# Whole matrices of single experts as pieces of the weight ring of a two-layer DeltaNet / dilated-attention / mixture-of-experts kernel

## The chip, the cores and the metric

The kernel runs on one core of a Trainium2 chip. The metric is the device time of one execution in microseconds (us), as the median of several runs. All weights and activations are float32 and start in HBM.

## The reference

One sequence of 512 tokens with 1024 features passes through two layers. Layer 0 mixes tokens with a gated DeltaNet, layer 1 with a dilated attention in three groups. Behind each of them stands the same feed-forward part, a hierarchical mixture of experts, and then an embedding gate. The change touches only the experts, so this is the part to see (`rms_norm`, the two token mixers and the embedding are left out):

```python
def hierarchical_moe(xn, w_rg, b_rg, w_re, b_re, w1, w3, w2):
    ...                       # 4 groups of 8 experts: each token picks a group, and 2 experts in it
    return grouped_expert_mlp(xt, eid, wts, w1, w3, w2).reshape(b, s, d)

def block_mlp(args):          # in grouped_expert_mlp, for the tokens xb of expert e
    xb, e = args
    hdn = jax.nn.silu(xb @ w1[e]) * (xb @ w3[e])
    return hdn @ w2[e]
```

There are 32 experts in each layer. `w1[e]` and `w3[e]` are 1024 x 512, `w2[e]` is 512 x 1024: each of these matrices is 2 MB, so the experts of both layers are 192 matrices, 402 MB of the 481 MB that the kernel moves.

## The kernel before

**The experts in pairs.** Each layer handles its 32 experts as 16 pairs. A pass of a pair has 64 slots for tokens of either expert, which stand beside each other in the columns of TensorE: the even expert's matmuls write partitions 0 to 63 of a PSUM bank, the odd expert's partitions 64 to 127. `expert_up` (its matmuls are line 1905) multiplies the gathered tokens with w1 or w3, `expert_down` (line 1929) the hidden rows with w2, and `spread` (line 1893) returns the weighted results of the pair before to the rows of the tokens.

**Pieces and slots.** The weights of a pair arrive in six pieces of 2 MB, numbered m = 0 to 5: two each of w1, w3 and w2. A piece holds, for both experts of the pair, half of the rows of one matrix: on each of the 128 partitions 8 KB of the even and 8 KB of the odd expert. Pieces go in turn through ten slots of 16 KB on each partition (`piece_slot`): piece n of the layer, counted through all pairs (n = 6 x pair + m, 96 in all), lies in slot n mod 10, and is loaded when piece n - 10 has been used.

**What sets the order.** SyncE (its queue is SPq) issues all loads of pieces from line 2103, strictly in order of n. Ahead of each it waits until the slot's last piece has been used, by the counts in `ended` and `s.frees`. Before the change these are, for m = 0 to 5: `half0`, `h1`, `half2`, `h3`, `half4` and `yps`, each raised by the last matmul that reads that piece, so every slot comes free on its own. TensorE in turn waits for each piece by `arrived`, directly ahead of the first matmul that reads it. In `pair`, TensorE's order is: up of w1 from piece 0, up from piece 1, a quarter of `spread` of the last pair, up of w3 from piece 2, a quarter of spread, up from piece 3, a quarter of spread, half of the next pair's token transposes (`turn_rows`, line 1808, which waits for the gather), the transposes of the hidden rows (line 1914), the last quarter of spread, the second half of `turn_rows`, and down from pieces 4 and 5. In the first pair of a layer there is nothing to spread.

**The gather.** For each pair GpSimd gathers the tokens' rows from HBM into `xg` by an indirect DMA (line 1795), on a DMA queue of its own. It is issued when VectorE has the pair's `index`, early in the pair before, and TensorE needs it in that pair's `turn_rows`.

**The ends of a layer.** Before the experts begin, pieces 0 to 5 and 8, 9 are already loaded during the token mixer (`prefetch_experts`, `prefetch_second`, `load_at_start`). Piece 7 is issued when the normed rows are stored, piece 6 when the first gather has landed, and piece 10 is the first that waits for an `ended` of this layer. Behind the last pair SyncE loads the embedding's inputs and weights (lines 2389 to 2393), and in layer 0 then the weights of the attention (line 78 and others).

```python
def ended(s, n):
    i, m = n // PIECES, n % PIECES
    return s.frees[m], (i + 1) * (2 if m == PIECES - 1 else 1)
```

Of the kernel before, what the change touches and what calls it, by code (L numbers as in the profile page):

```python
# [26 lines left out]
DC = D // P  # L27
HALF = 512
# [11 lines left out]
FC = FF // P  # L40
SLOTS = 64
# [25 lines left out]
class Ring:  # L67
# [44 lines left out]
def piece_slot(q, m):  # L112

    return (PIECES * q + m) % SLOTS_IN_RING, (PIECES * q + m) // SLOTS_IN_RING
# [14 lines left out]
def load_expert_pair(k, layer, pair, load):  # L129

    for m, (w, chunks) in enumerate(((k.w1, DC), (k.w3, DC), (k.w2, FC))):
        src = w[layer].rearrange("(q e) (p c) n -> q p e (c n)", e=2, c=chunks)
        for half in range(2):
            load(2 * m + half,
                 src[bass.ds(pair, 1), :, :, half * 2048:(half + 1) * 2048].rearrange("q p e x -> (q p) e x"))


def of_both(memory):

    return memory.rearrange("p (e x) -> p e x", e=2)  # L140


def prefetch_experts(sp, k, layer, slots=range(RING)):

    def load(m, src):
        if m in slots:
            k.R.load(sp, m, of_both(slot_memory(k, m)), src)

    load_expert_pair(k, layer, 0, load)


def load_at_start(sp, k, layer, m):

    def load(piece, src):
        if piece == m:
            sp.dma_start(of_both(slot_memory(k, m)), src).then_inc(k.R.landed[m], 16)

    load_expert_pair(k, layer, 0, load)


def prefetch_second(sp, k, layer, m, dead):


    def load(piece, src):
        if piece == m:
            sp.dma_start(of_both(slot_memory(k, piece_slot(1, m)[0])), src).then_inc(k.landed_more[m], 16)

    sp.wait_ge(*dead)
    load_expert_pair(k, layer, 1, load)
# [1553 lines left out]

def expert_semaphores(k, tag):
    s = Net()
    (s.slots, s.shift, s.ids, s.weighed, s.held, s.index, s.weight, s.weight_now, s.xg, s.xturned, s.xT, s.half0, s.half2,
     s.half4, s.h1, s.h3, s.silu, s.hidden, s.hidden_turned, s.hT, s.yps, s.high, s.low, s.Sb,
     s.spread, s.added, s.fetching) = (
         k.sem(f"{tag}_{name}") for name in
         ("slots", "shift", "ids", "weighed", "held", "index", "weight", "weight_now", "xg", "xturned", "xT", "half0", "half2",  # L1730
          "half4", "h1", "h3", "silu", "hidden", "hidden_turned", "hT", "yps", "high", "low", "Sb",
          "spread", "added", "fetching"))
    return s

# [161 lines left out]

def expert_up(pe, k, m, half, memory, out, done, arrived):

    if arrived:
        arrived(2 * m + half)  # L1900
    w = memory(2 * m + half).rearrange("p (e c n) -> p e c n", e=2, c=DC // 2)
    for c in range(DC // 2):
        at = half * DC // 2 + c
        for e in range(2):
            last = pe.matmul(out[e * SLOTS:(e + 1) * SLOTS, :], k.xT[:, at, e * SLOTS:(e + 1) * SLOTS], w[:, e, c, :],  # L1905
                             start=(at == 0), stop=(at == DC - 1))
    last.then_inc(done, 1)


def expert_turn(pe, k, s, i):  # L1910
# [7 lines left out]
def expert_down(pe, k, s, i, memory, arrived, alone=False):  # L1918
    pe.wait_ge(s.hT, i + 1)
    if not alone:  # L1920
        wait(pe, s.low, 2 * i)
    for c in range(FC):
        slot = 4 + c // 2
        if arrived and c % 2 == 0:
            arrived(slot)
        w = memory(slot).rearrange("p (e c n) -> p e c n", e=2, c=2)
        for n in range(2):
            for e in range(2):
                last = pe.matmul(k.bank[2 + n][e * SLOTS:(e + 1) * SLOTS, :], k.hT[:, c, e * SLOTS:(e + 1) * SLOTS],  # L1929
                                 w[:, e, c % 2, n * HALF:(n + 1) * HALF], start=(c == 0), stop=(c == FC - 1),  # L1930
                                 skip_group_check=True)
            if c == FC - 1:
                last.then_inc(s.yps, 1)
        if c == 1:
            last.then_inc(s.half4, 1)


def expert_scalar(act, k, s, i, alone=False):
# [21 lines left out]
def experts_tensor(pe, k, s, r, layer):  # L1960

    R = k.R
    landed = landed_counts(k, layer)

    def pair(j, q, first=False, last=False):

        i = TURN * j + q
        memory = lambda m: slot_memory(k, piece_slot(q, m)[0])

        def arrived(m):  # L1970
            slot, time = piece_slot(q, m)
            sem, base = landed[slot]
            pe.wait_ge(sem, j * (16 * TURN * PIECES // SLOTS_IN_RING) + (base + 16 * (time + 1)))

        if not (last or first):
            identify_tokens(pe, k, s, i + 1, i + 1)
            identify_weights(pe, k, s, i + 1, i + 1)
        pe.wait_ge(s.xT, 2 * i + 1)
        expert_up(pe, k, 0, 0, memory, k.bank[0], s.half0, arrived)
        pe.wait_ge(s.xT, 2 * i + 2)  # L1980
        expert_up(pe, k, 0, 1, memory, k.bank[0], s.h1, arrived)
        if first:
            identify_tokens(pe, k, s, i + 1, i + 1)
            identify_weights(pe, k, s, i + 1, i + 1)
        if first:
            pe.wait_ge(r.extra, 1)
        else:
            spread(pe, k, s, i - 1, (0, 1))
        expert_up(pe, k, 1, 0, memory, k.bank[1], s.half2, arrived)
        if not first:  # L1990
            spread(pe, k, s, i - 1, (2, 3))
        expert_up(pe, k, 1, 1, memory, k.bank[1], s.h3, arrived)
        if not first:
            spread(pe, k, s, i - 1, (4, 5))
        if not last:
            turn_rows(pe, k, s, i + 1, 0)
        expert_turn(pe, k, s, i)
        if not first:
            spread(pe, k, s, i - 1, (6, 7))
        if not last:  # L2000
            turn_rows(pe, k, s, i + 1, 1)
        expert_down(pe, k, s, i, memory, arrived)

    pe.wait_ge(r.places, 1)
    identify_tokens(pe, k, s, 0, 0)
    first_half(pe, k, r, (3,))
    pe.wait_ge(r.parts, 1)
    identify_weights(pe, k, s, 0, 0)
    turn_rows(pe, k, s, 0, 0)
    turn_rows(pe, k, s, 0, 1)  # L2010
    pe.wait_ge(r.kept, 3)
    turns = PAIRS // TURN
    for q in range(TURN):
# [65 lines left out]
def ended(s, n):  # L2079

    i, m = n // PIECES, n % PIECES
    return s.frees[m], (i + 1) * (2 if m == PIECES - 1 else 1)


def experts_loads(sp, k, s, r, layer):
# [3 lines left out]
    def load_of(j, q, pieces=range(PIECES)):  # L2089
        def load(m, src):  # L2090
            if m not in pieces:
                return
            slot = piece_slot(q, m)[0]
            n = PIECES * q + m
            if j is not None and n >= SLOTS_IN_RING:
                sem, count = ended(s, n - SLOTS_IN_RING)
                sp.wait_ge(sem, j * (TURN * (2 if sem is s.yps else 1)) + count)
            elif j is not None:
                sem, count = ended(s, TURN * PIECES + n - SLOTS_IN_RING)
                sp.wait_ge(sem, (j - 1) * (TURN * (2 if sem is s.yps else 1)) + count)  # L2100
            elif n >= SLOTS_IN_RING:
                sp.wait_ge(*ended(s, n - SLOTS_IN_RING))
            sp.dma_start(of_both(slot_memory(k, slot)), src).then_inc(landed[slot], 16)  # L2103
        return load

    store_rows(sp, k, r, layer)
# [37 lines left out]
def more_tensor(pe, k, s, i, pair):  # L2144
# [4 lines left out]
    pe.wait_ge(s.landed, (i + 1) * (16 * RING))  # L2149
    pe.wait_ge(s.xT, 2 * i + 2)  # L2150
    memory = lambda m: slot_memory(k, m)
    expert_up(pe, k, 0, 0, memory, k.bank[0], s.half0, None)
    expert_up(pe, k, 0, 1, memory, k.bank[0], s.h1, None)
    expert_up(pe, k, 1, 0, memory, k.bank[1], s.half2, None)
    expert_up(pe, k, 1, 1, memory, k.bank[1], s.h3, None)
    expert_turn(pe, k, s, i)
    expert_down(pe, k, s, i, memory, None, alone=True)
# [157 lines left out]
def feed_forward(k, layer, following):  # L2315
# [3 lines left out]
    m = more_semaphores(k, layer)  # L2319
    e = embed_semaphores(k, layer)  # L2320
    a = norm_semaphores(k, "ahead") if layer == 0 else None
    s.frees = (s.half0, s.h1, s.half2, s.h3, s.half4, s.yps)
    settled = [(s.added, 8 * (PAIRS - 1) + 2 * (t + 1)) for t in range(NT)]
    by_scalar, by_vector = (0, 1, 2), (3,)
    with nc_block(k) as block:
# [52 lines left out]
        @block.sync  # L2378
        def _(sp):
            def more(slot, src):  # L2380
                sp.dma_start(of_both(slot_memory(k, slot)), src).then_inc(m.landed, 16)

            load_at_start(sp, k, layer, 1 if layer == 0 else 3)
            for dst, src in embedded(k, layer, 0):
# [359 lines left out]
```

## Time and profile before

| what | value |
|---|---|
| median of 3 runs | 1817.9 us (1817.21 to 1818.48) |
| the profiled execution's own time | 1808.5 us |
| its span, first to last instruction | 1806.7 us |
| TensorE busy | 1719.9 us, 95% of the span |
| VectorE, ScalarE, GpSimd busy | 38%, 25%, 6% |
| moved by DMA | 481.06 MB, 266 GB/s over the span |
| DMA queue of SyncE | 104896 packets, 471.64 MB |
| loads of expert matrices (`ring<-in_w`) | 192 of 2048 KB |
| granted TensorE clock, mean | 0.991 |

TensorE appears as PE (matmuls) and PEld (its weight loads), VectorE as DVE, ScalarE as ACT, GpSimd as POOL. A busy TensorE is not a TensorE at its peak, as the ends of matmuls are modelled. Layer 0's experts run from about 449 to 901 us, layer 1's from about 1278 to 1731 us, and these two stretches are alike to within a microsecond in every step read below.

### The profile page before, as it was taken

What the parts mean: (1) busy time and instruction counts of PE and PEld (TensorE: products, weight loads), DVE (VectorE), ACT (ScalarE), POOL (GpSimd) and SP (SyncE); (2) the same over time, 40 slices, a digit from 0 to 9 for tenths busy, and PEclk for the clock granted to TensorE, in tenths of its full rate; (3) what the DMA queues carried; (4) which work ended last, traced back from release to release, by engine and by line L of the source; (5) the groups of instructions that cost most, each with busy time, mean ns of one, the idle gap of its engine ahead of it and who ended that gap; (6) DMA issues with size and microseconds to landing.
All of it is one profiled execution on the core that took longest, in us unless ns stands there. A gap on an engine that the chain in (4) does not pass through costs nothing. (4 is left out here: it accounts for less than half of the span.)

```text
span 1806.7 us, 19800 instructions
## 1 busy us (share of the span) xinstructions
PE 1719.9 (95%) x7340; PEld 829.7 (46%) x7340; DVE 683.8 (38%) x1342; ACT 443.2 (25%) x666; POOL 114.1 (6%) x174
## 2 busy tenths in 40 slices
PE   7999999997999999998998999998899999989898
PEld 4555566643334434333355565564343443433343
DVE  5666444414234334232332113356233433423241
ACT  5555133312011011010124606543101101101020
POOL 0034700000000000000000000000000000000000
PEclk9999999998999999999999999999999999999999
DMA  8122232275999999999971020036899999999941
GB/s 277 50 80 67 84 82 71 82 291 215 408 420 420 420 420 420 421 421 421 413 266 47 1 102 0 1 140 248 348 421 420 421 420 420 421 421 422 421 180 47
DMA packets 109577, 481.06 MB, mean 266 GB/s; under 512 B 22208, under 2 KB 39360, under 8 KB 58304
## 3 DMA queue, kind: packets, MB, share of 16 engines
q1 hardware_dynamic: 104896, 471.64, 65.1%
q0 software_dynamic: 4608, 8.40, 1.3%
q8 instruction: 52, 0.85, 0.2%
q14 instruction: 21, 0.17, 0.0%
HBM read 476.33 MB, written 12.06 MB: 270 GB/s over the span
## 5 line engine op out<-in xcount | busy, mean ns | idle before, releaser
L1905 PE MATMUL bank<-ring,xT 128*64 128x512 f32 x2048 | 463.5, 598 | 30.4 <-DMA ring<-in_w 30.0
L1905 PEld LDWEIGHTS bank<-ring,xT 128*64 128x64 f32 x2048 | 142.5, 137 | 295.7 <-issue 274.9
L1857 DVE TENSOR_TENSOR H<-H,bank 128x512 f32<-128x512 f32 x240 | 154.0, 683 | 311.6 <-PE bank L1893 311.6
L1929 PE MATMUL bank<-ring,sg 128*64 128x512 f32 x1024 | 228.3, 598 | 0.0
L1929 PEld LDWEIGHTS bank<-ring,sg 128*64 128x64 f32 x1024 | 70.7, 137 | 134.2 <-issue 126.2
L639 PE MATMUL bank<-ring,ring 128*128 128x512 f32 x256 | 127.5, 607 | 0.0
L624 PE MATMUL bank<-ring,ring 128*128 128x512 f32 x256 | 112.9, 593 | 0.0
L2273 PE MATMUL bank<-ring,ring 128*128 128x512 f32 x256 | 110.5, 592 | 0.0
L1847 DVE SCALAR_TENSOR_TENSOR low<-bank,weight_now,high 128x512 fp32r<-128x512 f32 x64 | 48.0, 751 | 159.0 <-ACT high L1951 155.7
L1945 ACT ACTIVATE sg<-bank 128x512 f32<-128x512 f32 x32 | 19.1, 597 | 360.7 <-PE bank L1914 360.7
L1893 PE MATMUL bank<-high,Sb 128*128 128x512 f32 x240 | 106.8, 445 | 0.0
L1951 ACT ACTIVATE high<-bank,weight_now 128x512 fp32r<-128x512 f32 x64 | 44.0, 687 | 228.1 <-PE bank L1929 227.9
L1893 PE MATMUL bank<-low,Sb 128*128 128x512 f32 x240 | 95.1, 396 | 0.0
L1337 PE MATMUL bank<-ring,ring 128*128 128x512 f32 x192 | 86.8, 592 | 0.0
L1795 POOL DMA_INDIRECT xg<-rows,index x32 | 31.9, 996 | 813.0 <-DVE index L1779 732.3
L1893 PEld LDWEIGHTS bank<-high,Sb 128*128 128x128 f32 x240 | 45.3, 189 | 79.1 <-issue 73.0
L1943 ACT ACTIVATE sg<-bank 128x512 f32<-128x512 f32 x32 | 19.1, 598 | 241.8 <-PE bank L1905 241.8
L2273 PEld LDWEIGHTS bank<-ring,ring 128*128 128x128 f32 x256 | 48.3, 190 | 59.3 <-issue 59.3
L624 PEld LDWEIGHTS bank<-ring,ring 128*128 128x128 f32 x256 | 47.3, 190 | 53.9 <-issue 53.5
L1823 DVE TENSOR_TENSOR sg<-sg,bank 128x512 f32<-128x512 f32 x32 | 22.0, 687 | 101.3 <-PE bank L1905 101.3
L649 PE MATMUL bank<-ring,ring 128*128 128x512 f32 x128 | 57.3, 594 | 0.0
L815 DVE SCALAR_TENSOR_TENSOR ring<-bank,conv_w,ring 128x511 f32<-128x511 f32 (+2 forms) x72 | 53.9, 748 | 2.5
(326 smaller groups left out, 1930.7 us busy)
## 6 DMA issues: line engine op xcount, KB each, us to landing
ring<-in_w SPq DMA_DIRECT2D x192, 2048.0 KB, 31.4
ring<-in_w_heads SPq DMA_DIRECT2D x16, 1024.0 KB, 5.2
ring<-in_w_ple_gate SPq DMA_DIRECT2D x4, 2048.0 KB, 28.7
ring<-in_w_kv SPq DMA_DIRECT2D x3, 2048.0 KB, 21.4
ring<-in_b_w_q SPq DMA_DIRECT2D x3, 2048.0 KB, 20.8
inverses<-ring SPq DMA_DIRECT2D x16, 256.0 KB, 4.0
ring<-in_a_w_out SPq DMA_DIRECT2D x2, 2048.0 KB, 8.0
ring<-inverses SPq DMA_DIRECT2D x16, 256.0 KB, 3.1
```

The costliest lines, as they stand in the source:

```text
L624: m = pe.matmul(bank[j][:, :], w[:, c, j, :], k.xnT[:, c, :], start=(c == 0), stop=(c == DC - 1))
L639: m = pe.matmul(bank[j][:, :], w[:, c, j, :], k.xnT[:, c, :], start=(c == 0), stop=(c == DC - 1))
L649: yield pe.matmul(bank[OUT_BANKS[u]][:, :], k.oT[:, c, t * P:(t + 1) * P], w[:, c, :], start=(c == 0), stop=(c == HEADS - 1), skip_group_c ...
L815: ins = dve.scalar_tensor_tensor(out[:, n:], x[:, 0:SEQ - n], tap(CONV - 1 - n), out[:, n:], ALU.mult, ALU.add)
L1337: last = pe.matmul(bank_of(n)[:, :], w[:, c, :], k.xhT[:, c, :], start=(c == 0), stop=(c == DC - 1))
L1847: dve.scalar_tensor_tensor(low, k.bank[2 + n][:, :], k.weight_now[:, 0:1], high, ALU.mult, ALU.subtract).then_inc(s.low, 1)
L1857: dve.tensor_tensor(out, out, k.bank[6 + j % 2][:, :], ALU.add).then_inc(s.added, 1)
L1893: last = pe.matmul(k.bank[6 + j % 2][:, :], k.Sb[:, t * P:(t + 1) * P], part, start=(m == 0), stop=(m == 1))
L1905: last = pe.matmul(out[e * SLOTS:(e + 1) * SLOTS, :], k.xT[:, at, e * SLOTS:(e + 1) * SLOTS], w[:, e, c, :], start=(at == 0), stop=(at == ...
L1929: last = pe.matmul(k.bank[2 + n][e * SLOTS:(e + 1) * SLOTS, :], k.hT[:, c, e * SLOTS:(e + 1) * SLOTS], w[:, e, c % 2, n * HALF:(n + 1) * H ...
L1951: act.activation(parts_of(k, n)[0], k.bank[2 + n][:, :], ACT.Copy, scale=k.weight_now[:, 0:1]).then_inc(s.high, 1)
L2273: last = pe.matmul(k.bank[j % 2][:, :], k.xnT[:, c, t * P:(t + 1) * P], w[:, c, :], start=(c == 0), stop=(c == DC - 1))
```

## The change

A piece now holds the whole matrix of one expert, one row of 16 KB on each partition: piece 2m is the even expert's, 2m + 1 the odd one's (m = 0, 1, 2 for w1, w3, w2). The source of each load is thereby one unbroken 2 MB of HBM. The number of pieces, their size, the slots and the order of loads stay. As each half of the up product, and each chunk of the down product, reads both experts, TensorE waits for both pieces of a matrix ahead of its first matmul, and both slots of a matrix come free together, behind its last matmul. The semaphores `half0`, `half2` and `half4` are gone. The matmuls, their shapes and their order stay as they are.

```diff
 def load_expert_pair(k, layer, pair, load):
     for m, (w, chunks) in enumerate(((k.w1, DC), (k.w3, DC), (k.w2, FC))):
-        src = w[layer].rearrange("(q e) (p c) n -> q p e (c n)", e=2, c=chunks)
-        for half in range(2):
-            load(2 * m + half,
-                 src[bass.ds(pair, 1), :, :, half * 2048:(half + 1) * 2048].rearrange("q p e x -> (q p) e x"))
+        src = w[layer].rearrange("(q e) (p c) n -> q e p (c n)", e=2, c=chunks)
+        for e in range(2):
+            load(2 * m + e, src[bass.ds(pair, 1), e].rearrange("q p x -> (q p) x"))
...
 def expert_up(pe, k, m, half, memory, out, done, arrived):
-    if arrived:
-        arrived(2 * m + half)
-    w = memory(2 * m + half).rearrange("p (e c n) -> p e c n", e=2, c=DC // 2)
+    if arrived and half == 0:
+        arrived(2 * m)
+        arrived(2 * m + 1)
+    w = [memory(2 * m + e).rearrange("p (c n) -> p c n", c=DC) for e in range(2)]
     for c in range(DC // 2):
         at = half * DC // 2 + c
         for e in range(2):
-            last = pe.matmul(..., w[:, e, c, :],
+            last = pe.matmul(..., w[e][:, at, :],
                              start=(at == 0), stop=(at == DC - 1))
-    last.then_inc(done, 1)
+    if done:
+        last.then_inc(done, 1)
...
 def expert_down(pe, k, s, i, memory, arrived, alone=False):
+    if arrived:
+        arrived(4)
+        arrived(5)
+    w = [memory(4 + e).rearrange("p (c n) -> p c n", c=FC) for e in range(2)]
     for c in range(FC):
-        slot = 4 + c // 2
-        if arrived and c % 2 == 0:
-            arrived(slot)
-        w = memory(slot).rearrange("p (e c n) -> p e c n", e=2, c=2)
...
-        if c == 1:
-            last.then_inc(s.half4, 1)
...
 def ended(s, n):
     i, m = n // PIECES, n % PIECES
-    return s.frees[m], (i + 1) * (2 if m == PIECES - 1 else 1)
+    return s.frees[m], (i + 1) * (2 if m >= PIECES - 2 else 1)
...
-    s.frees = (s.half0, s.h1, s.half2, s.h3, s.half4, s.yps)
+    s.frees = (s.h1, s.h1, s.h3, s.h3, s.yps, s.yps)
```

The other edits drop `of_both` from the destinations of the loads and pass `None` for the semaphores that are gone.

## Rows read from the trace of the kernel before

**Rows 1.** The page: busy engines, the span in 40 slices of 45 us
```profile
PE 1719.9 (95%) x7340; PEld 829.7 (46%) x7340; DVE 683.8 (38%) x1342; ACT 443.2 (25%) x666; POOL 114.1 (6%) x174
GB/s 277 50 80 67 84 82 71 82 291 215 408 420 420 420 420 420 421 421 421 413 266 47 1 102 0 1 140 248 348 421 420 421 420 420 421 421 422 421 180 47
```

**Rows 2.** Windows: stretch, length, busy time by engine, PEclk, DMA share, GB/s
```profile
1280.00:1290.00 10.00, 10.00 (x56) 3.50 (x53) 0.56 (x5) 0.60 (x1) 0.99 (x1) 1.00 0.96 378
1410.00:1470.00 60.00, 60.00 (x300) 24.10 (x297) 21.21 (x45) 6.05 (x10) 1.98 (x2) 1.00 1.01 421
1650.00:1700.00 50.00, 45.17 (x216) 19.22 (x218) 16.77 (x34) 3.17 (x5) 0.99 (x1) 1.00 1.01 422
```

**Rows 3.** Timeline of TensorE, two undisturbed pairs: start, us, what
```profile
1361.23 7.09 PE L1905 MATMUL bank<-ring,xT 128*64 128x512 f32 x32
1388.39 7.09 PE L1905 MATMUL bank<-ring,xT 128*64 128x512 f32 x32
```

**Rows 4.** Timeline, layer 1's last pair, with its waits
```profile
1707.19 3.65 PE L1905 MATMUL bank<-ring,xT 128*64 128x512 f32 x16 [1.31 <-DMA ring<-in_w]
1712.08 3.65 PE L1905 MATMUL bank<-ring,xT 128*64 128x512 f32 x16
1717.05 3.65 PE L1905 MATMUL bank<-ring,xT 128*64 128x512 f32 x16 [0.19 <-DMA ring<-in_w]
1723.42 7.26 PE L1929 MATMUL bank<-ring,sg 128*64 128x512 f32 x32
1727.03 0.20 PEld L1929 LDWEIGHTS bank<-ring,sg 128*64 128x64 f32 x4 [0.84 <-DMA ring<-in_w]
1730.61 3.70 PE L1540 MATMUL bank<-ring 128*128 128x512 f32 x8
```

**Rows 5.** Timeline of TensorE, layer 1's first pair
```profile
1286.26 7.09 PE L1905 MATMUL bank<-ring,xT 128*64 128x512 f32 x32
1296.47 1.12 PE L1808 MATMUL bank<-consts,xg 128*128 128x128 f32 x4 [3.12 <-DMA xg<-rows,index]
1306.88 7.09 PE L1905 MATMUL bank<-ring,xT 128*64 128x512 f32 x32
```

**Rows 6.** Issues of line 2103 at 1282.6, 1286.1, 1303.3 and 1306.7 us
```profile
L2103 SPq DMA_DIRECT2D ring<-in_w x1: 368/368/368, 1282.6 to 1282.6; - x1
DMA to landing us min/median/max: 7.6/7.6/7.6
...
L2103 SPq DMA_DIRECT2D ring<-in_w x1: 368/368/368, 1286.1 to 1286.1; - x1
DMA to landing us min/median/max: 10.7/10.7/10.7
...
L2103 SPq DMA_DIRECT2D ring<-in_w x1: 367/367/367, 1303.3 to 1303.3; - x1
DMA to landing us min/median/max: 8.4/8.4/8.4
...
L2103 SPq DMA_DIRECT2D ring<-in_w x1: 368/368/368, 1306.7 to 1306.7; - x1
```

**Rows 7.** Windows in which only rows of 8 KB arrive, then only of 2 KB
```profile
1230.00:1240.00 10.00, 10.00 (x37) 5.63 (x38) 3.68 (x6) 2.48 (x4) 0.00 (x0) 1.00 1.01 427
396.00:403.00 7.00, 7.00 (x18) 3.05 (x17) 1.52 (x3) 0.00 (x0) 0.00 (x0) 1.00 1.01 427
898.00:912.00 14.00, 14.00 (x49) 6.90 (x46) 6.66 (x11) 6.31 (x10) 0.00 (x0) 1.00 1.05 386
```

**Rows 8.** The chain of waits: the gathers of layer 1's first two pairs
```profile
1272.34 4.14 DMA xg<-rows,index
1287.63 8.80 DMA xg<-rows,index
```

**Rows 9.** Timeline: the third gather, and the transposes of its rows
```profile
1309.47 0.99 POOL L1795 DMA_INDIRECT xg<-rows,index  x1 [20.86 <-DVE index L1779]
1324.35 0.60 PE L1808 MATMUL bank<-consts,xg 128*128 128x128 f32 x4
```

**Rows 10.** All loads of line 2103: waits behind them, issue to landing
```profile
  PE bank L1905: 30.0, 35
DMA to landing us min/median/max: 7.5/32.6/40.3
```

**Rows 11.** SyncE's timeline at the end of layer 1
```profile
1706.16 4.62 SPq L2391 DMA_DIRECT2D ring<-in_w_ple_gate  x1
1710.83 15.03 SPq L2393 DMA_DIRECT2D ring<-in_w_ple_gate  x1
```

More of the change, by code:

```diff
@@ L131, in load_expert_pair @@
     for m, (w, chunks) in enumerate(((k.w1, DC), (k.w3, DC), (k.w2, FC))):
-        src = w[layer].rearrange("(q e) (p c) n -> q p e (c n)", e=2, c=chunks)
-        for half in range(2):
-            load(2 * m + half,
-                 src[bass.ds(pair, 1), :, :, half * 2048:(half + 1) * 2048].rearrange("q p e x -> (q p) e x"))
-def of_both(memory):
-    return memory.rearrange("p (e x) -> p e x", e=2)
+        src = w[layer].rearrange("(q e) (p c) n -> q e p (c n)", e=2, c=chunks)
+        for e in range(2):
+            load(2 * m + e, src[bass.ds(pair, 1), e].rearrange("q p x -> (q p) x"))
 def prefetch_experts(sp, k, layer, slots=range(RING)):
@@ L146, in load @@
         if m in slots:
-            k.R.load(sp, m, of_both(slot_memory(k, m)), src)
+            k.R.load(sp, m, slot_memory(k, m), src)
     load_expert_pair(k, layer, 0, load)
@@ L155, in load @@
         if piece == m:
-            sp.dma_start(of_both(slot_memory(k, m)), src).then_inc(k.R.landed[m], 16)
+            sp.dma_start(slot_memory(k, m), src).then_inc(k.R.landed[m], 16)
     load_expert_pair(k, layer, 0, load)
@@ L165, in load @@
         if piece == m:
-            sp.dma_start(of_both(slot_memory(k, piece_slot(1, m)[0])), src).then_inc(k.landed_more[m], 16)
+            sp.dma_start(slot_memory(k, piece_slot(1, m)[0]), src).then_inc(k.landed_more[m], 16)
     sp.wait_ge(*dead)
@@ L1725, in expert_semaphores @@
     s = Net()
-    (s.slots, s.shift, s.ids, s.weighed, s.held, s.index, s.weight, s.weight_now, s.xg, s.xturned, s.xT, s.half0, s.half2,
-     s.half4, s.h1, s.h3, s.silu, s.hidden, s.hidden_turned, s.hT, s.yps, s.high, s.low, s.Sb,
+    (s.slots, s.shift, s.ids, s.weighed, s.held, s.index, s.weight, s.weight_now, s.xg, s.xturned, s.xT,
+     s.h1, s.h3, s.silu, s.hidden, s.hidden_turned, s.hT, s.yps, s.high, s.low, s.Sb,
      s.spread, s.added, s.fetching) = (
          k.sem(f"{tag}_{name}") for name in
-         ("slots", "shift", "ids", "weighed", "held", "index", "weight", "weight_now", "xg", "xturned", "xT", "half0", "half2",
-          "half4", "h1", "h3", "silu", "hidden", "hidden_turned", "hT", "yps", "high", "low", "Sb",
+         ("slots", "shift", "ids", "weighed", "held", "index", "weight", "weight_now", "xg", "xturned", "xT",
+          "h1", "h3", "silu", "hidden", "hidden_turned", "hT", "yps", "high", "low", "Sb",
           "spread", "added", "fetching"))
@@ L1904, in expert_up @@
         for e in range(2):
-            last = pe.matmul(out[e * SLOTS:(e + 1) * SLOTS, :], k.xT[:, at, e * SLOTS:(e + 1) * SLOTS], w[:, e, c, :],
+            last = pe.matmul(out[e * SLOTS:(e + 1) * SLOTS, :], k.xT[:, at, e * SLOTS:(e + 1) * SLOTS], w[e][:, at, :],
                              start=(at == 0), stop=(at == DC - 1))
-    last.then_inc(done, 1)
+    if done:
+        last.then_inc(done, 1)
 def expert_turn(pe, k, s, i):
@@ L1929, in expert_down @@
                 last = pe.matmul(k.bank[2 + n][e * SLOTS:(e + 1) * SLOTS, :], k.hT[:, c, e * SLOTS:(e + 1) * SLOTS],
-                                 w[:, e, c % 2, n * HALF:(n + 1) * HALF], start=(c == 0), stop=(c == FC - 1),
+                                 w[e][:, c, n * HALF:(n + 1) * HALF], start=(c == 0), stop=(c == FC - 1),
                                  skip_group_check=True)
@@ L1978, in pair @@
         pe.wait_ge(s.xT, 2 * i + 1)
-        expert_up(pe, k, 0, 0, memory, k.bank[0], s.half0, arrived)
+        expert_up(pe, k, 0, 0, memory, k.bank[0], None, arrived)
         pe.wait_ge(s.xT, 2 * i + 2)
@@ L1988, in pair @@
             spread(pe, k, s, i - 1, (0, 1))
-        expert_up(pe, k, 1, 0, memory, k.bank[1], s.half2, arrived)
+        expert_up(pe, k, 1, 0, memory, k.bank[1], None, arrived)
         if not first:
@@ L2102, in load @@
                 sp.wait_ge(*ended(s, n - SLOTS_IN_RING))
-            sp.dma_start(of_both(slot_memory(k, slot)), src).then_inc(landed[slot], 16)
+            sp.dma_start(slot_memory(k, slot), src).then_inc(landed[slot], 16)
         return load
@@ L2151, in more_tensor @@
     memory = lambda m: slot_memory(k, m)
-    expert_up(pe, k, 0, 0, memory, k.bank[0], s.half0, None)
+    expert_up(pe, k, 0, 0, memory, k.bank[0], None, None)
     expert_up(pe, k, 0, 1, memory, k.bank[0], s.h1, None)
-    expert_up(pe, k, 1, 0, memory, k.bank[1], s.half2, None)
+    expert_up(pe, k, 1, 0, memory, k.bank[1], None, None)
     expert_up(pe, k, 1, 1, memory, k.bank[1], s.h3, None)
@@ L2380, in more @@
             def more(slot, src):
-                sp.dma_start(of_both(slot_memory(k, slot)), src).then_inc(m.landed, 16)
+                sp.dma_start(slot_memory(k, slot), src).then_inc(m.landed, 16)
             load_at_start(sp, k, layer, 1 if layer == 0 else 3)
```

## The prediction

> **What bounds the kernel now.** I read the page first: TensorE is busy 95% of the span, which looks like a TensorE-bound kernel, but the line of GB/s beside it stands at 420 to 422 through nearly all of both expert stretches [rows 1]. So there are two candidates there. The windows view settles which holds when: at 1410 to 1470 us TensorE is busy all 60 us, at 1650 to 1700 us only 45.2 of 50, with the same 421 to 422 GB/s in both [rows 2]. The reader is to see a stream of DMA that never pauses and a TensorE that at first has work in store and later doesn't.
>
> The timeline gives the two rates. An undisturbed pair takes TensorE 1388.39 - 1361.23 = 27.2 us [rows 3]. A pair's weights, six pieces of 2.097 MB and a quarter MB of gathered rows, are 12.85 MB, and at 421 GB/s take 30.5 us. TensorE is faster by 3.3 us a pair; the pieces loaded ahead of the layer hide that for most of the layer, then it waits for pieces: 30.0 us of such waits in both layers on the matmuls of line 1905 [rows 10]. In layer 1's last pair it starts at 1707.19, when piece 1 lands, waits again at 1717.05 for piece 3, and inside the down product at 1727.03 for piece 5, the last of the layer [rows 4]. If TensorE alone set the end, the last down product would end at 1306.88 + 15 x 27.2 = 1714.9 [rows 5], but it ends at 1730.6 [rows 4]. So the end of a layer's experts is the end of the DMA stream plus the work behind its last pieces, with 15.7 us before TensorE binds instead. What the change does is worth what it does to three things: when the stream starts to run without a gap, how fast it runs, and what is left behind its last landings. Layer 0 is alike, so each is counted twice.
>
> **Start of the stream (a loss).** Piece 10 is the first that waits for a slot. Today it is issued at 1282.6, when the first half of w1's product ends, and lands 7.6 us later, at 1290.2 [rows 6]. After the change slot 0 comes free with slot 1, which today is at 1286.1 [rows 6]. Piece 6, issued before, has landed by then, as it precedes piece 10 in the queue, so nothing covers this: piece 10 lands at about 1286.1 + 7.7 = 1293.8, 3.6 us later, and the stream behind it moves with it. The next pauses would be at pieces 12 and 14. Slot 2 now comes free with slot 3, 3.5 us later than today, with piece 11 still on its way: covered. Slot 4 comes free with slot 5, at the end of the first down product: piece 14 is issued at 1306.7 in place of 1303.3 [rows 6]. Piece 13 then lands at 1310.3 (today at 1306.7, since piece 14 lands at 1311.7 and a piece takes 5.0); piece 14's data can begin 7.7 - 5.0 = 2.7 us after its issue, at 1309.4, so this is covered with 0.9 us to spare, of which I count 0.7. Later the queue is deeper, up to a median of 32.6 us from issue to landing [rows 10], and a slot that comes free 3.6 to 8.6 us later doesn't empty it. Start: +3.6 us a layer.
>
> **The gather (a loss of unknown size).** The first gather, with little beside it, lands in 4.1 us, the second, amid pieces, in 8.8 [rows 8]. TensorE waits 3.1 us for it in the first pair [rows 5]. The 4.7 us more is time in which its rows of 4 KB stand in line with rows of 8 KB on the same DMA engines; behind rows of 16 KB it is between nothing more and twice that. No row shows such a mix, so the bounds are +0 and +4.4 us (from a median of 8.5 to 12.9) and I take the middle, +2.2: half the cost may lie in the bytes under way rather than in whole rows. It delays the end of the first down product and with it piece 14, less the 0.7 us to spare: +1.5 us a layer (0 to 3.7). In the other pairs a gather is issued at 1309.47 and needed at 1324.35, 14.9 us later [rows 9]: even 12.9 is hidden, with 2 us left.
>
> On this the Trainium skill has a rule (DMA: Bandwidth & Descriptors, section on queues, rings and completion order): a DMA engine goes round its queues one packet at a time. If a packet here is a row, the whole extra wait doubles, the +4.4 above, and the sum would be 4.4 us higher over both layers; the trace agrees that a gather beside the pieces waits longer, 8.8 for 4.1 us, but not by which unit.
>
> **The rate of the stream (the gain).** From rows of this trace: only 8 KB rows come at 427 GB/s, only 2 KB rows at 386 [rows 7]. By engine (16) that is 307.0 ns for 8192 B and 84.9 ns for 2048 B: 36.1 ns for each 1000 B and a fixed 10.9 ns for a row. A row of 16384 B would take 592.3 + 10.9 = 603.2 ns: 434.6 GB/s, +1.8%. That is one bound as long as the two kinds of rows differ in nothing but length; the 2 KB rows are also scattered over a wider matrix, which would put too much of the difference on the row. The other bound is that 8 KB is already long enough and nothing changes. I take the middle, +0.9%. From piece 10 to piece 95 there are 85 landings of 2.097 MB, at 427 GB/s 4.91 us each, 417.5 us; 0.9% of it is -3.7 us a layer (0 to -7.4).
>
> The Trainium skill (same page, section on where 436 GB/s comes from) puts a ceiling of 435.2 GB/s on what all 16 engines write together. The clean windows are 1.9% below it; by that rule the gain cannot be over 7.8 us a layer, and the change could at best break even.
>
> **The end (a loss).** In the last pair the pieces land at 1702.2, 1707.2, 1712.1, 1717.05, about 1722 and 1727.03 [rows 4]. Today TensorE has done half of w1's product when piece 1 lands and half of w3's when piece 3 lands. Afterwards w1's product starts as a whole at 1707.2, ends with its quarter of spread at 1715.5, and w3's waits for piece 3 at 1717.05: 3.6 + 1.1 us more stand there before the point at which today's 3.65 us of line 1905 start. From that point to the down product are 1723.42 - 1717.05 = 6.4 us, so down starts at 1728.1, behind the landing of piece 5, and needs 7.0 us without its inner wait of now: it ends at 1735.1 for 1730.6. Tail: +4.5 us a layer. In the pairs before it TensorE takes 28.3 of 30.5 us in this manner, so it doesn't fall behind the stream.
>
> **Beside the path, at nothing.** The matmuls are the same in number, shape and order. Three semaphore raises fewer. SyncE's issues, 256 rows down to 128 each, are hidden by the queue ahead. The embedding's second weights wait for the first w1 slot of the last pair, today at 1710.83 [rows 11]; 3.6 us later they are still behind the stream's last pieces, which end at 1727, and TensorE is there only at 1745. If that cover were gone it would cost up to 3.6 us. Loads made during the token mixers land long before use.
>
> **The sum.** Per layer 3.6 + 1.5 + 4.5 - 3.7 = +5.9 us; both layers +11.8. On the profiled execution's 1808.5 us (span 1806.7 and 1.8 around it) that is 1820.3. The median of the runs is 9.4 us above that execution, of which no part is explained by the rows; I add the difference to the median: 1817.9 + 11.8 = 1829.7 us. Lowest by the bounds: 3.6 + 0 + 4.5 - 7.4 = +0.7 a layer, 1819.3. Highest: 3.6 + 3.7 + 4.5 = 11.8 a layer, 1841.5.
>
> **Rivals.** (a) The stream gains more than the rows bound, and the kernel gets faster. The place is each piece's transfer, the price is 4.2 us a layer for each percent, and it decides from 1.9% up (8.1 us of start and tail with a free gather), or 2.3% with the gather as I take it. At 3% it is 8.1 - 12.2 = -4.1 a layer, 1809.7 us. For it: one unbroken 2 MB in place of halves of rows from two matrices, and the fit without any fixed cost would go to 443 GB/s, +3.6%. Against it: the DMA share in the clean windows is already 1.01, and 427 there is steady to 1 GB/s in both layers. (b) The rate doesn't move, since rows of 8 KB are long enough, or since the engines cut a row of 16 KB into what they move today, so that the change doesn't do what it says. Then 3.6 + 1.5 + 4.5 = 9.6 a layer, 1837.1 us (16.2 to 23.6 more). (c) The gather passes its 14.9 us, say 17: TensorE waits 8.2 us in the first pair and 2.1 in each of 14 more, 37.6 us on top of the 1714.9 at which it alone would end, so 1752.5 for 1730.6: about +22 a layer, 1862 us. It would have to take over three times its extra of now.
>
> **How the numbers follow.** A measurement of this kernel tells some 0.2%, 3.6 us, from no change. Forecast (+1.4 to +16): 0.50. Rival (a): 0.20. Rival (b): 0.25. Rival (c): 0.05. Faster by over 3.6 us comes from (a), and a little from costs of the start that a queue hides unseen: 0.22. Within 3.6 us is the low end of the forecast and the threshold of (a): 0.14. Slower is the rest, 0.64. The range runs from 1811 us, which takes in the nearer half of (a), to 1842 us, the high bound of (b); (c) and the far half of (a) are left out. The forecast's own range is 1819 to 1834.
>
> **What will show it.** The rate: GB/s of a clean window, 427 now, 431 expected, and the landing of the last piece of layer 1 against that of piece 10. The start: piece 10 issued with piece 11 and landing 3.6 us later against the start of the first pair's product, and a dip of GB/s below the 378 of 1280 to 1290 [rows 2]. The gather: its landing time, 8.5 us now, near 10.7. The tail: the last down product ends 8.1 us behind the last landing, in place of 3.6. I am wrong if the clean rate passes 435 or stays at 427, if the gather reaches 15 us, or if the pause at the start is hidden by a load that I take to be done.

## The result, and the profile after

The changed kernel takes 1824.4 us (median of 6 runs, 1822.1 to 1827.1) against 1817.3 us of the kernel before on the same chips: the ratio is 1.0037, with a 95% interval of 1.0027 to 1.0048. It is slower by some 7 us (6.7 by the ratio, 7.1 by the medians). The forecast was slower by 11.8 us: its direction held and its size was too large.

The profiled execution of the changed kernel took 1823.6 us, with a span of 1821.8. The page, first for the kernel after (compare [rows 1]), in the same order of lines, and with its packets and the first line of its chain of waits:

```profile
PE 1727.1 (95%) x7340; PEld 836.8 (46%) x7340; DVE 685.5 (38%) x1342; ACT 443.0 (24%) x666; POOL 114.2 (6%) x174
GB/s 274 50 80 63 87 82 70 104 277 220 371 426 428 426 426 427 427 427 427 410 202 47 1 101 0 1 139 256 293 417 427 428 426 426 427 428 427 427 143 47
...
q1 hardware_dynamic: 80320, 471.64, 63.8%
...
PE 20%; DMA 10%; DVE 1%; issue 0%; SPq 0%; ACT 0%; DVEq 0%; POOLq 0%
```

The reader is to see two things in the line of GB/s. The plateaus stand at 426 to 428 where they stood at 420 to 422: the rows of 16 KB do come faster. And the slice in which each plateau begins is lower than before (371 for 408 in layer 0, 293 for 348 in layer 1): the stream begins with a pause. How large the pause is can't be read there, as the slices of 45 us of the two kernels don't start at the same place in the work; the rear edges (202 for 266, 143 for 180) show nothing of the end of the stream for the same reason. There are 24576 packets fewer, as 49152 rows of 8 KB became 24576 rows of 16 KB.

The windows view of the kernel after: the stream (before: 421, [rows 2]), and the start of layer 1's experts:

```profile
1410.00:1470.00 60.00, 60.00 (x290) 24.28 (x292) 22.39 (x46) 5.14 (x8) 1.98 (x2) 1.00 1.01 426
1290.00:1300.00 10.00, 10.00 (x50) 3.45 (x48) 0.54 (x4) 0.60 (x1) 0.90 (x1) 0.87 0.47 169
```

The last line is the pause that was forecast. TensorE begins the first product at 1288.38, and from piece 6 on SyncE has nothing it may load until that product ends. Issues of the loads at that place, in the kernel after:

```profile
L2097 SPq DMA_DIRECT2D ring<-in_w x2: 327/380/432, 1297.5 to 1297.9; - x2
DMA to landing us min/median/max: 9.3/11.7/14.0
```

Pieces 10 and 11 are issued together at 1297.5, 9.1 us behind the start of the product, where before piece 10 followed after 4.1 us (after 5.8 us in the second trace of before, which comes below: 1.6 us of the difference are not the change's). They land at 1306.8 and 1311.9.

The timeline of TensorE after, the first pair and then the last pair of layer 1:

```profile
1288.38 9.14 PE L1900 MATMUL bank<-ring,xT 128*64 128x512 f32 x32
1297.73 7.09 PE L1900 MATMUL bank<-ring,xT 128*64 128x512 f32 x32
1310.15 1.12 PE L1802 MATMUL bank<-consts,xg 128*128 128x128 f32 x4 [5.33 <-DMA xg<-rows,index]
1312.91 7.13 PE L1925 MATMUL bank<-ring,sg 128*64 128x512 f32 x32
...
1727.58 3.65 PE L1900 MATMUL bank<-ring,xT 128*64 128x512 f32 x16 [1.58 <-DMA ring<-in_w]
1732.29 3.65 PE L1900 MATMUL bank<-ring,xT 128*64 128x512 f32 x16
1738.67 7.09 PE L1925 MATMUL bank<-ring,sg 128*64 128x512 f32 x32
1745.68 3.70 PE L1534 MATMUL bank<-ring 128*128 128x512 f32 x8
```

The wait for the gather (second row of line 1900 to line 1802) is 5.33 us for 3.12 [rows 5]. In the last pair, both halves of w3's product (the two rows of line 1900) stand behind the landing of piece 3 at 1727.5, where before the second half alone did ([rows 4], at 1717.05). The last piece lands at 1737.3, issued at 1695.3 and 42.0 us under way:

```profile
L2097 SPq DMA_DIRECT2D ring<-in_w x2: 328/380/431, 1694.9 to 1695.3; - x2
DMA to landing us min/median/max: 37.4/39.7/42.0
```

### The profile page after: what moved, and what is told of

Read it like the earlier page. It is cut to its first block and busy times, and to the rows that moved or that the text cites. A ratio compares the mean times of both kernels' runs of the same rounds, so it can differ in the third digit from the quotient of the medians.

```text
span 1821.8 us, 19836 instructions
## 1 busy us (share of the span) xinstructions
PE 1727.1 (95%) x7340; PEld 836.8 (46%) x7340; DVE 685.5 (38%) x1342; ACT 443.0 (24%) x666; POOL 114.2 (6%) x174
## 3 DMA queue, kind: packets, MB, share of 16 engines
q1 hardware_dynamic: 80320, 471.64, 63.8%
## 5 line engine op out<-in xcount | busy, mean ns | idle before, releaser
L1900 PE MATMUL bank<-ring,xT 128*64 128x512 f32 x2048 | 468.9, 606 | 32.4 <-DMA ring<-in_w 32.4
L1900 PEld LDWEIGHTS bank<-ring,xT 128*64 128x64 f32 x2048 | 147.6, 139 | 297.5 <-issue 296.2
L1887 PEld LDWEIGHTS bank<-high,Sb 128*128 128x128 f32 x240 | 45.3, 189 | 79.1 <-issue 73.0
```

Of the source, the lines that this page charges most:

```text
L1887: last = pe.matmul(k.bank[6 + j % 2][:, :], k.Sb[:, t * P:(t + 1) * P], part, start=(m == 0), stop=(m == 1))
```

## The experiments

**A second trace of before.** The two first traces are 15.1 us apart in their spans and the medians only 7. Of those 15.1 us, 10.5 lie in the two expert stretches (452.5 to 457.8 and 452.2 to 457.4) and 4.5 between them, in work that the change doesn't touch. So the kernel before ran once more, with nothing edited.

> The kernel before, unchanged, for a second trace. The first trace of before is from an execution of 1808.5 us, 9 us under the median, that of the changed kernel from one of 1823.6 at its median. Between the two traces 10.4 us lie in the two expert stretches and 4.5 us in the attention between them, where nothing was changed: there lines 1195 and 1347 took 4.3 us more, at the lower granted clock. Theory: those 4.5 us, and the 1.5 us by which the first product of each layer took longer (9.1 for 7.6 us), are a matter of the clock that differs from one execution to the next; then this trace shows expert stretches of 452 us each to within 3 us, and some execution of before near 1817 shows its extra time at the low clock outside of the steady stream. Rival: the change itself keeps the clock low; then this trace repeats the 7.6 us first products and a clock of 0.991.

Its execution took 1815.95 us, with a span of 1814.2. Both expert stretches are 454.0 us long, and the part between them 381.6 us (377.2 in the first trace, 381.7 in the kernel after). The first product of layer 1 in the first trace of before, and then in this one, from the timeline of TensorE:

```profile
1278.47 7.58 PE L1905 MATMUL bank<-ring,xT 128*64 128x512 f32 x32
```

```profile
1284.08 9.17 PE L1905 MATMUL bank<-ring,xT 128*64 128x512 f32 x32
...
1730.83 7.29 PE L1929 MATMUL bank<-ring,sg 128*64 128x512 f32 x32
1738.05 3.70 PE L1540 MATMUL bank<-ring 128*128 128x512 f32 x8
```

The 9.1 us of the first product and the 4.5 us between the layers thus belong to no change. The rival is not all wrong, though: the mean granted clock is 0.984 to 0.986 in the six runs of the changed kernel and 0.987 to 0.991 in 23 of the kernel before, so the change does leave TensorE longer at the lower clock. One place where that costs time is shown with the gather below. This second trace is the one to set the others beside. By it the change costs 3.8 us in layer 0's experts and 3.4 in layer 1's, 7.2 in all, and nothing elsewhere (between 381.7 for 381.6, behind 76.0 in both). That is the difference of the medians (7.1) to within rounding.

From here on each layer is cut into three parts at two landings: the start, from the first product to the landing of piece 16 (by then loads stand in line, and later frees are covered); the stream, from there to piece 95, 79 landings on; and the tail, from there to the end of the last down product. The landings are the times of issue plus the time to landing of each load. Each row is one trace. The kernels in the table that have not been named yet come below. In us, layer 0 / layer 1:

| kernel | start | stream | tail | whole | ratio to before |
|---|---|---|---|---|---|
| before, second trace | 45.2 / 45.5 | 405.1 / 404.8 | 3.7 / 3.7 | 454.0 / 454.0 | |
| the change | 49.8 / 50.6 | 399.5 / 398.3 | 8.5 / 8.5 | 457.8 / 457.4 | 1.0037 |
| the change, repeated (source named as runs of 8 KB) | 50.7 / 50.4 | 398.9 / 398.0 | 8.4 / 8.4 | 458.1 / 456.8 | 1.0029 |
| coarse waits, 8 KB rows | 47.8 / 49.1 | 404.8 / 405.0 | 8.3 / 8.3 | 460.9 / 462.5 | 1.0086 |
| coarse waits, unbroken source, 8 KB rows | 49.0 / 48.8 | 405.1 / 403.9 | 8.3 / 8.3 | 462.4 / 461.0 | 1.0067 |
| late frees alone | 47.5 / 48.9 | 405.1 / 404.7 | 3.7 / 3.7 | 456.2 / 457.3 | 1.0033 |
| last pair in halves | 50.7 / 50.8 | 398.9 / 398.5 | 5.5 / 6.8 | 455.1 / 456.2 | 1.0010 |
| pairs 0, 1, 14, 15 in halves | 45.4 / 45.3 | 400.5 / 399.6 | 3.7 / 3.7 | 449.6 / 448.6 | 0.9950 |

**Coarse waits with the old layout.** The change without its rows:

```diff
 def expert_up(pe, k, m, half, memory, out, done, arrived):
-    if arrived:
-        arrived(2 * m + half)
+    if arrived and half == 0:
+        arrived(2 * m)
+        arrived(2 * m + 1)
...
 def expert_down(pe, k, s, i, memory, arrived, alone=False):
+    if arrived:
+        arrived(4)
+        arrived(5)
...
-    s.frees = (s.half0, s.h1, s.half2, s.h3, s.half4, s.yps)
+    s.frees = (s.h1, s.h1, s.h3, s.h3, s.yps, s.yps)
```

> The layout of before (half of the rows of both experts, rows of 8 KB), but with the waits and the freeing of the change: both pieces waited for ahead of a matrix, both freed behind it. My theory: the change is a loss at both ends of each layer and a gain in rate. From the traces of before and after, start to landing of piece 10 is 5.5 and 6.7 us longer, last landing to end of the last down product 4.7 us longer in each layer, the stream between them 5.0 and 6.2 us shorter. Without the gain in rate there remain 5.5 + 6.7 + 2 x 4.7 = 21.6 us, perhaps 2 less with a gather that isn't held up by long rows: +18 to +22 us on before, ratio 1.010 to 1.012; GB/s stay at 421 in the stream and at 427 in the clean windows. Rival: the rate comes from the order in which slots are freed, not from the rows; then this is at +7, with 427 GB/s in the stream. Second rival: coarse waits cost nothing once the clock is set aside; then +0 to +4.

Measured: ratio 1.0086 (1.0070 to 1.0101), 1831.2 us for 1817.0. That is 14 us, under the 18 to 22 that I expected. Some 2.7 us of the miss come from the sum, which was taken from the first trace of before, whose first products were 1.1 and 1.6 us quicker at a higher clock; the rest was not taken apart. Against the second trace the parts are +2.6 and +3.6 at the start, +4.6 in each tail, and nothing in the stream, 15.3 in all in the two layers. The rate is the old one, in the windows of this kernel:

```profile
1410.00:1470.00 60.00, 60.00 (x292) 24.30 (x290) 21.54 (x44) 5.14 (x8) 1.98 (x2) 1.00 1.01 421
```

Both rivals fall: the order in which slots come free does not bring the rate, and coarse waits cost time.

**Late frees alone.** Of the three terms only the start is left:

```diff
-    return s.frees[m], (i + 1) * (2 if m == PIECES - 1 else 1)
+    return s.frees[m], (i + 1) * (2 if m >= PIECES - 2 else 1)
...
-    s.frees = (s.half0, s.h1, s.half2, s.h3, s.half4, s.yps)
+    s.frees = (s.h1, s.h1, s.h3, s.h3, s.yps, s.yps)
```

> The kernel before with one thing of the change: the two slots of a matrix are freed together behind its last matmul; TensorE still waits for each piece on its own, and rows are 8 KB. My theory: of the three terms (start, rate, tail) only the start is left. The kernel with coarse waits and frees had piece 16 land 2.6 and 3.6 us later against the first product than the second trace of before, and a tail of 8.2 for 3.7 us. So here +2.6 to +3.6 us a layer, +5 to +7 in all, ratio 1.003 to 1.004, and a tail of 3.7 us. Rival: the later frees are harmless, as later loads make up for the pause; then 0 to +2.

Measured: ratio 1.0033 (1.0024 to 1.0043), +6.1 us; the start is 2.3 and 3.4 us longer, tail and stream are as before. The theory holds in each part, and layer 0 is below its 2.6 for a reason of its own: there the first product took 7.6 us, for 8.8 in the second trace of before, as the clock came back earlier. With these 1.2 us put back the pause is 3.5 us, and in layer 1 (9.0 for 9.2 us) 3.6. Later loads don't make up for the pause.

**The last pair in halves.** The changed kernel, but the loads of pair 15 come as before, with their own waits and semaphores. The core of the edit; `cut` is true for that pair:

```diff
 def load_expert_pair(k, layer, pair, load):
     for m, (w, chunks) in enumerate(((k.w1, DC), (k.w3, DC), (k.w2, FC))):
+        if halved(pair):
+            src = w[layer].rearrange("(q e) (p c) n -> q p e (c n)", e=2, c=chunks)
+            for half in range(2):
+                load(2 * m + half,
+                     src[bass.ds(pair, 1), :, :, half * 2048:(half + 1) * 2048].rearrange("q p e x -> (q p) e x"))
+            continue
...
 def expert_up(pe, k, m, half, memory, out, done, arrived, cut=False):
-    if arrived and half == 0:
+    if arrived and cut:
+        arrived(2 * m + half)
+    elif arrived and half == 0:
...
 def ended(s, n, within=False):
+    if not within and halved(i) and m in (0, 2, 4):
+        return (s.half0, s.half2, s.half4)[m // 2], 1 + sorted(HALVED).index(i)
```

> The changed kernel, but the last pair of each layer comes as before: in halves of rows, with a wait for each piece and its own semaphores. My theory: 4.7 us of each layer's loss stand behind the last landing, so this is 9.4 us faster than the changed kernel, near before - 2 us (ratio 0.997 to 1.000), and the last down product ends 3.7 us behind the last landing in place of 8.4. Rival: TensorE's own work, not the landings, sets the end there; then it is as the changed kernel, +7 us.

Measured: ratio 1.0010 (1.0000 to 1.0020), 1818.4 us. It is 5 to 6 us better than the change (by the ratios, by the medians), not 9.4. The tail is 5.5 and 6.8 us, not 3.7. The timeline says why:

```profile
1707.37 7.09 PE L1953 MATMUL bank<-ring,sg 128*64 128x512 f32 x32
1714.29 7.04 PE L1923 MATMUL bank<-ring,xT 128*64 128x512 f32 x32
1722.38 3.65 PE L1923 MATMUL bank<-ring,xT 128*64 128x512 f32 x16
```

The down product of pair 14, still coarse, ends at 1714.3, and the last pair's first product runs through its 32 matmuls without a wait: TensorE is behind the landings (1708.9 and 1713.8 for the two pieces of w1), where before it arrived ahead of them. The coarse pair delays its successor.

**The first and the last pair in halves.** The same kernel with `HALVED = (0, 15)`.

> The changed kernel, but both the first and the last pair of each layer come in halves of rows with a wait and a freeing for each piece; the 14 pairs between them are whole matrices. My theory: this keeps the gain in rate (5.0 and 6.2 us) and avoids the losses at both ends (5.5, 6.7 and 2 x 4.7 us): before - 8 to - 11 us, ratio 0.994 to 0.996. Piece 10 lands 11.7 to 12 us behind the first product's start, as before. Rival: the start costs nothing that the stream doesn't make up, so that only the tail counts; then it is as the kernel with the last pair alone in halves, near before - 2.

Measured: ratio 0.9983 (0.9973 to 0.9994), 1814.2 us: faster than before by 3 us, and not by 8 to 11. Whole stretches of 453.2 and 451.8 us; the tail is 5.6 and 4.7 us, and piece 15 lands 1.1 and 1.8 us later against the first product than in the second trace of before (41.4 and 42.2 for 40.2 and 40.4; the landing of piece 16 is not in this trace, so the kernel has no row in the table). The sign is right, and what remains at both ends is what the next kernel goes after.

**Four pairs in halves.** `HALVED = (0, 1, 14, 15)`, with the last turn of the loop over pairs written out, since only a pair whose number is known when the program is built can be told apart:

```diff
-    with pe.Fori(1, turns) as j:
+    with pe.Fori(1, turns - 1) as j:
         for q in range(TURN):
             pair(j, q)
+    for q in range(TURN):
+        pair(turns - 1, q)
```

> The changed kernel, but pairs 0, 1, 14 and 15 of each layer come in halves of rows with a wait and a freeing for each piece, and pairs 2 to 13 as whole matrices (the loop's last turn is written out for that). With pairs 0 and 15 alone in halves the start was 1.1 and 1.8 us late and the tail 5.6 and 4.8 us in place of 3.7. Theory: the rest at the start is the second gather behind the 16 KB rows of pair 1, the rest of the tail is the coarse pair 14, which brings TensorE late to pair 15. Then start and tail are as before, and the stream keeps 6.1 us x 68 of 80 landings = 5.2 us a layer: before - 8 to - 10 us, ratio 0.9945 to 0.996. Rival: the mix of rows itself costs the rate; then no better than before - 3.

Measured: ratio 0.9950 (0.9937 to 0.9963), 1808.1 us for 1817.1. Start and tail are those of before, the stream is 4.6 and 5.3 us shorter. The last pair in its timeline, with TensorE ahead of the landings again:

```profile
1705.78 3.65 PE L1923 MATMUL bank<-ring,xT 128*64 128x512 f32 x16 [0.34 <-DMA ring<-in_w]
1710.65 3.65 PE L1923 MATMUL bank<-ring,xT 128*64 128x512 f32 x16
1715.64 3.65 PE L1923 MATMUL bank<-ring,xT 128*64 128x512 f32 x16 [0.19 <-DMA ring<-in_w]
1722.01 7.30 PE L1953 MATMUL bank<-ring,sg 128*64 128x512 f32 x32
1729.24 3.70 PE L1553 MATMUL bank<-ring 128*128 128x512 f32 x8
```

This kernel beats both the changed one and the one before. Which of the two added pairs brings how much was not tried apart, nor was the written-out turn of the loop tried alone; but start, stream and tail each came out as the theory had them.

**Row length or unbroken source.** Two things are new in a load of the change: its rows are 16 KB long, and its source is one stretch of 2 MB. Two kernels were to part them, by naming each row as two runs of 8 KB or four of 4 KB, in source and slot alike:

```diff
+def cut(memory):
+    return memory.rearrange("p (u x) -> p u x", u=2)
...
-            sp.dma_start(slot_memory(k, slot), src).then_inc(landed[slot], 16)
+            sp.dma_start(cut(slot_memory(k, slot)), cut(src)).then_inc(landed[slot], 16)
```

> The changed kernel, but each load names its source and its slot as two runs of 8 KB on each partition in place of one of 16 KB; the bytes, their places and all waits are those of the change. Theory: the gain is one of row length. If the runs stay apart, the packets are back at about 104900, the stream at 421 GB/s, the clean windows at 427, and the time is that of the kernel with coarse waits, about +14 us on before. Rival: the gain comes from an unbroken source of 2 MB; then 427 in the stream, and +7 us, with 104900 packets. If the packets stay near 80300, the runs were joined again, and the run tells nothing.

> The same with four runs of 4 KB on each partition. By the fit through 2 KB (386 GB/s) and 8 KB (427) a row costs 10.9 ns on top of 36.1 ns for each 1000 B: 4 KB rows would come at 413 GB/s in clean windows, near 408 in the stream, and with 74 landings of 4.91 us longer by 3.4% from before's rate the layer is some 12 us longer still than with 8 KB rows. Rival: 4 KB is already long enough; then as the run with 8 KB rows.

Measured: 80320 packets in both, as in the changed kernel, so the runs were joined again; the run tells nothing on rows. As repeats of the changed kernel they stand at 1.0029 (1.0020 to 1.0039) and at 1823.6 us in one run, with 426 GB/s in the stream.

The next kernel keeps the runs apart by where they go. The even and the odd expert's pieces of a matrix always have two adjacent slots and are freed together, so each can write half of its row into either slot:

```diff
+def two_slots(k, slot):
+    whole, at = (k.ring, slot) if slot < RING else (k.ring2, 0) if slot < RING + 2 else (k.ring3, 0)
+    at, e = at - at % 2, slot % 2
+    return whole[:, at:at + 2, e * 2048:(e + 1) * 2048]
...
+                sp.dma_start(two_slots(k, slot), src.rearrange("p (h x) -> p h x", h=2)).then_inc(landed[slot], 16)
```

> The changed kernel, in which each load from piece 10 on still reads one unbroken matrix of 2 MB, with the same waits and frees, but writes it as two rows of 8 KB on each partition: the first half of each row into the even slot of the pair of slots, the second half into the odd one. (Runs cut only in name were joined again in the two runs before, so that those repeated the changed kernel.) Theory: the gain in rate is one of the length of a row. Then packets are back near 102000, the stream at 421 GB/s, piece 16 to 95 take 405 us in place of 399, and the time is that of coarse waits with rows of 8 KB, before + 13 us, ratio 1.007 to 1.010. Rival: the gain comes from the unbroken source; then 427 GB/s, 399 us and + 6 us, ratio 1.003 to 1.004, with the same number of packets.

Measured: ratio 1.0067 (1.0049 to 1.0085), 1830.6 us for 1818.7. The packets of SyncE's queue and the stream, from the page and the windows view of this kernel:

```profile
q1 hardware_dynamic: 102336, 471.64, 64.3%
...
1410.00:1470.00 60.00, 60.00 (x290) 24.22 (x288) 21.55 (x44) 5.75 (x9) 1.98 (x2) 1.00 1.01 420
```

With an unbroken source and rows of 8 KB the stream is back at 420, and its 79 landings take 405.1 and 403.9 us. The gain in rate is one of the length of the row; the unbroken source gives none. An unbroken target gives none either: before the change the two rows of a load lay side by side in the slot, 16 KB in one piece, at 421 GB/s. In these kernels the rate goes with the stretch that is unbroken at both ends, and so do the packets.

## Why the prediction was right, and where it was off

**Start.** Predicted +3.6 for the pause and +1.5 for the gather, +5.1 us a layer; measured +4.6 and +5.1. The pause alone, in the kernel with late frees, is 2.3 and 3.4, and 3.5 and 3.6 once the first products are brought to one length: the 3.6 was right. The gather with rows of 16 KB took a median of 10.5 us where rows of 8 KB gave 8.5 and 8.4, +2.0 to +2.1 for the +2.2 taken in the middle of 0 and 4.4. In the first pair TensorE waited 5.3 us in place of 3.1. Of the doubling that the rule in the Trainium skill (DMA: Bandwidth & Descriptors, section on queues, rings and completion order) would give, if a packet is a row, the trace shows half. With rows of 8 KB and coarse waits the gather kept 8.5 us, whether the source was unbroken or not, so it is the rows that lengthen it. The difference between the start of the change and that with coarse waits and old rows is 2.0 and 1.5 us, for a term predicted at 1.5; but 1.3 of the 2.0 are a first product that was quicker in layer 0 of the coarse kernel (7.8 for 9.0 us).

That this term came out near has some luck in it, as the prediction left out a part of the mechanism. Behind the longer wait the granted clock is at its lower level. TensorE's transposes behind the gather in the coarse kernel, its clock there, and the same windows in the changed kernel (whose transposes, in the timeline above, took 1.12 us for these 0.71):

```profile
1309.32 0.71 PE L1808 MATMUL bank<-consts,xg 128*128 128x128 f32 x4 [2.85 <-DMA xg<-rows,index]
...
1309.00:1312.00 3.00, 2.44 (x16) 1.80 (x18) 1.93 (x5) 0.60 (x1) 0.00 (x0) 1.00 1.02 431
```

```profile
1310.00:1313.00 3.00, 2.85 (x14) 2.52 (x16) 1.15 (x3) 0.60 (x1) 0.00 (x0) 0.50 1.02 437
```

From the first transpose to the down product the changed kernel needs 2.8 us, the coarse one 1.9. So piece 14 is issued 3.3 us later against the first product (31.7 for 28.4), of which 2.4 are the gather and 0.9 this clock. At the landing of piece 16, 1.5 us of the 3.3 are left: 1.8 were made up on the way, where I counted 0.7, and the two errors cancel in part. The lower clock stands behind that wait in both layers of the changed kernel. Shorter waits were not always free of it: in the first trace of before 2.7 and 3.1 us of waiting were followed by the lower clock too, in the second trace 2.5 and 3.2 us were not.

**Tail.** Predicted +4.5 us a layer, measured +4.8 in both. The step, that half of w3's product moves behind the landing of piece 3, is in the timeline as it was told.

**Rate.** This is the term that was mis-sized. Predicted -3.7 us a layer; measured -5.6 and -6.6 over the landings from piece 16 on. The fit through rows of 2 and of 8 KB had given +1.8% for rows of 16 KB. I had doubted it, since the 2 KB rows are scattered, and taken half of its gain. The measured gain lies between that bound and my middle: 1.4% by the GB/s of the stream (420 or 421 to 426 or 427), 1.4 and 1.6% by its landings (79 of them, where the prediction counted 85). At 1.5% the term is -6.2 and my sum +3.4 a layer, 1824.7 us, which is what was measured. The clean windows (stretches in which nothing but expert pieces arrives) that I named as the place to look are too short to tell: in windows of 7 or 8 us with pieces of before alone 425 to 430 GB/s were found, with pieces of the change 424 to 438, and a shift of 1 us moved one of them from 435 to 424. The 427 of before was thus not steady to 1 GB/s, as I had it against rival (a). The ceiling of 435.2 GB/s in the Trainium skill (same page, section on where 436 GB/s comes from) agrees with the stream, where none of the 45 us slices is above 428; as that section would have it, the change did not break even.

**The sum.** By the second trace of before, +3.8 and +3.4 us for the +5.9 forecast for each layer. That the execution in the first trace was 9.4 us under the median, which I had left unexplained, is the clock for the larger part: the second trace's span is 7.5 us longer with nothing changed.

**The rivals.** (a), a gain beyond 1.9%, did not come; (b), no gain, is excluded by the stream itself, at 426 to 428 for 420 to 422; what no gain costs is seen in the two coarse kernels with 8 KB rows, +14 and +12 us, where the prediction's sum without the gather gives 16.2; (c), the gather beyond 14.9 us, did not come: its longest was 12.2.

**At nothing.** Between and behind the expert stretches the changed kernel and the second trace of before agree to 0.1 us (381.7 for 381.6 and 76.0 for 76.0), so the embedding's weights, issued later, cost nothing.

## What to carry to other kernels

A longer row was worth 1.5% of a stream that uses the DMA engines fully, and a fit of time per row through two lengths that the trace already held came near it from above (1.8%). What it cost here was not in the stream but at its two ends, where a larger unit of waiting and freeing delays the first load and piles work behind the last landing. Here coarse pieces in the middle and fine ones for the first two and last two pairs of a stage kept most of the gain, avoided the loss and turned 1.0037 into 0.9950. One fine pair at each end was not enough (0.9983): the coarse pair beside it still delayed the gather and the last pair.

## What the runs showed of the hardware that I had not expected

The granted clock. Two executions of one program differed by 1.6 us in the same 32 matmuls (7.58 and 9.17 us), and by 4.4 us in the attention, in each case behind a gap in which TensorE had little or no work; the clock there stood at its lower level of 1.2 GHz for some microseconds longer in the one than in the other. Windows of layer 0's start, in the first trace of before and in the second:

```profile
450.00:452.00 2.00, 2.00 (x10) 0.62 (x8) 0.32 (x2) 0.00 (x0) 0.00 (x0) 0.98 1.00 422
```

```profile
450.00:452.00 2.00, 2.00 (x7) 0.56 (x5) 0.09 (x1) 0.00 (x0) 0.00 (x0) 0.50 1.03 434
```

TensorE had begun its product at 448.8 and at 448.5, behind a wait of 1.3 and of 1.7 us for the first gather; the granted clock (third from the end) is back at 0.98 in the one and at 0.50 in the other. A difference of a few microseconds between two single traces has to be located before it is counted.

The queue of SyncE. Before, with 256 rows a load, late loads held SyncE for some 4.6 us each in their issue; with 128 rows two go out 0.4 us apart and are under way for 37 and 42 us. SyncE's 11% of the chain of waits, in the page of the kernel before, are gone:

```profile
PE 15%; SPq 11%; DMA 3%; DVE 1%; issue 0%; ACT 0%; DVEq 0%; POOLq 0%
```

No time is seen to come from that by itself: in the kernel with four pairs in halves the last issues, of 256 rows again, stand 4.6 us apart, and it is the fastest.
